# Reordering the hand-over between units of a chunked RWKV-7 scan: Gram halves together, turns between the W products

### Which function is being tuned?

```python
def rwkv7_scan(r, w, k, v, a, b):
    def step(state, inp):
        r_t, w_t, k_t, v_t, a_t, b_t = inp
        sa = jnp.einsum('bhvk,bhk->bhv', state, a_t)
        state = (state * w_t[:, :, None, :] + sa[..., None] * b_t[:, :, None, :]
                 + v_t[..., None] * k_t[:, :, None, :])
        y_t = jnp.einsum('bhvk,bhk->bhv', state, r_t)
        return state, y_t
    ...
```

### What was edited?

The blocks are renumbered: where block number was 4 x head + pair of chunks, it is now 4 x (pair // 2) + 2 x head + pair % 2 (`place`), so that the first Gram half fills banks 0 and 1, and blocks 0 to 3, of both heads, and the second half banks 2 and 3. The list `GRAM` goes. In TensorE's order both Gram halves stand back to back ahead of the product of state step 6, the two fix products follow each other, the first turning of `Lm` stands ahead of the product of step 7, and the four turns stand between the W products, with `y_mm` behind the second turn. In VectorE's order `klo` (`squares_low`) comes ahead of the second `missed`, both `fixed` and state step 7 come ahead of the third and fourth `within`, and state step 4 ahead of the first `inverse`. ScalarE's order follows, with `squares` ahead of `inverse_turned(0)`.

```diff
--- before.py
+++ after.py
@@ -225,7 +225,10 @@
 
         G4 = [slice(0, NQ // 2), slice(NQ // 2, NQ)]
         HALVES = (slice(0, CH), slice(CH, P))
-        GRAM = (0, 2, 1, 3)
+
+        def place(hh, cp):
+
+            return 4 * (cp // 2) + 2 * hh + cp % 2
 
         jv, hval = vec[:, V_JV:V_JV + NJ * J_N], vec[:, V_HVAL:V_HVAL + HALO]
 
@@ -504,10 +507,10 @@
                     act.activation(odd[:, :, 1, :], nat[par][HALVES[1], :, 0, :], ACT.Copy).then_inc(sem("vu_odd"), 1)
 
                 after_pair = it % 2 and it + 2 < NU
+                if nxt:
+                    squares(it + 1)
                 if end:
                     inverse_turned(0)
-                if nxt:
-                    squares(it + 1)
                 if after_pair:
                     lora_out(it + 2, 1)
                 if end:
@@ -523,22 +526,25 @@
                 chain_u(it - 2, 7)
                 if begin:
                     l_turned(0)
-                if it > 2 and par:
-                    y_evac((it - 3) // 2)
-                if begin:
                     turned(it, 0)
                 if end:
                     w_evac(0)
+                if begin:
+                    turned(it, 1)
+                if it > 2 and par:
+                    y_evac((it - 3) // 2)
+                if end:
                     w_evac(1)
                 if begin:
-                    l_turned(1)
-                    turned(it, 1)
+                    turned(it, 2)
                 if end:
                     w_evac(2)
+                if begin:
+                    l_turned(1)
+                if end:
                     w_evac(3)
                 if not begin:
                     break
-                turned(it, 2)
                 rt_evac(it, 0, 0)
                 turned(it, 3)
                 rt_evac(it, 0, 1)
@@ -877,12 +883,11 @@
 
                 def within(n):
 
-                    b = GRAM[n]
-                    qs = slice(2 * b, 2 * b + 2)
+                    qs = slice(2 * n, 2 * n + 2)
 
                     def both(k):
 
-                        own = ps[:, b, 0:2 * P].rearrange("p (q k s) -> p q k s", q=2, k=2)[:, :, k, :]
+                        own = ps[:, n, 0:2 * P].rearrange("p (q k s) -> p q k s", q=2, k=2)[:, :, k, :]
                         return own.unsqueeze(2).to_broadcast([P, 2, 2, CH])
 
                     low = bc(cm(C_LOW), 2).rearrange("p q (e s) -> p q e s", e=2)
@@ -907,10 +912,10 @@
                 if end:
                     missed(0)
                 chain_s(it - 2, 5)
+                if end and nxt:
+                    squares_low(it + 1)
                 if end:
                     missed(1)
-                if end and nxt:
-                    squares_low(it + 1)
                 if begin:
                     within(0)
                 if it == 0:
@@ -923,14 +928,12 @@
                     normed(1)
                 if end:
                     fixed(0)
+                    fixed(1)
                 if it == 0:
                     normed(2)
+                chain_s(it - 2, 7)
                 if begin:
                     within(2)
-                if end:
-                    fixed(1)
-                chain_s(it - 2, 7)
-                if begin:
                     within(3)
                 if it == 0:
                     for e in range(QCH):
@@ -955,12 +958,11 @@
                 for lev in range(NLEV):
                     if lev < NLEV - 1:
                         joint(lev + 1, 0)
-                    else:
-                        inverse(it, 0)
                     chain_s(pi, lev)
                     if lev < NLEV - 1:
                         joint(lev + 1, 1)
                     else:
+                        inverse(it, 0)
                         inverse(it, 1)
                     if nxt and lev == 0:
                         kk_unit(it + 1)
@@ -1085,8 +1087,8 @@
             scaled(0)
             for it in range(NU):
                 par = it % 2
-                for n, b in enumerate(GRAM):
-                    qs = slice(2 * b, 2 * b + 2)
+                for n in range(4):
+                    qs = slice(2 * n, 2 * n + 2)
                     pool.wait_ge(sem("am"), it * 4 + n + 1)
                     pool.tensor_tensor(Tr[par][:, qs, :], Tr[par][:, qs, :].bitcast(F32), bc(ident, 2), ALU.add).then_inc(sem("t0"), 1)
 
@@ -1357,33 +1359,33 @@
 
                 def w_mm(cp):
 
-                    pe.wait_ge(sem("xf"), pi * 2 + 2)
+                    pe.wait_ge(sem("xf"), pi * 2 + (2 if cp else 1))
                     need(pe, "wd", pi * NCP + cp - 1 if cp > 1 else 0)
                     b = 4 + cp % 2
                     for hh in range(2):
-                        mm(ps[HALVES[hh], b, 0:P], nat[pi % 2][:, cp, 1, HALVES[hh]], Xf[:, 4 * hh + cp, :])
+                        mm(ps[HALVES[hh], b, 0:P], nat[pi % 2][:, cp, 1, HALVES[hh]], Xf[:, place(hh, cp), :])
                     for hh in range(2):
-                        last = mm(ps[:, b, (1 + hh) * P:(2 + hh) * P], Km[pi % 2][:, 4 * hh + cp, :], Xf[:, 4 * hh + cp, :], start=False)
+                        last = mm(ps[:, b, (1 + hh) * P:(2 + hh) * P], Km[pi % 2][:, place(hh, cp), :], Xf[:, place(hh, cp), :], start=False)
                     last.then_inc(sem("wd_mm"), 1)
 
                 def am_mm(half):
 
                     pe.wait_ge(sem("scaled"), it * 3 + 3)
                     if end:
-                        pe.wait_ge(sem("tr"), pi * 2 + 2)
+                        pe.wait_ge(sem("tr"), pi * 2 + half + 1)
                     else:
                         pe.wait_ge(sem("s_ev"), QCH)
                     for i in range(4):
                         n, e = i // 2, i % 2
                         c = 4 * half + i
                         for hh, r in enumerate(HALVES):
-                            last = mm(ps[HALVES[e], 2 * hh + half, n * P:(n + 1) * P], ar[r, c * CH:(c + 1) * CH], kb[r, c, :, :].rearrange("p k t -> p (k t)"), start=(n == 0))
+                            last = mm(ps[HALVES[e], 2 * half + hh, n * P:(n + 1) * P], ar[r, c * CH:(c + 1) * CH], kb[r, c, :, :].rearrange("p k t -> p (k t)"), start=(n == 0))
                             if i == 3:
                                 last.then_inc(sem("am_mm"), 1)
 
                 def lt_mm(g):
 
-                    pe.wait_ge(sem("am"), it * 4 + 3 + g)
+                    pe.wait_ge(sem("am"), it * 4 + 2 + 2 * g)
                     for n, q in enumerate(range(4 * g, 4 * g + 4)):
                         last = pe.transpose(pairs(g)[:, n, 1, :], Lm[:, q, :], ident)
                     last.then_inc(sem("lt_mm"), 1)
@@ -1412,7 +1414,7 @@
 
                 def first_blocks(g):
 
-                    pe.wait_ge(sem("t0"), it * 4 + 3 + g)
+                    pe.wait_ge(sem("t0"), it * 4 + 2 + 2 * g)
                     pe.wait_ge(sem("lt"), it * 2 + g + 1)
                     if end:
                         pe.wait_ge(sem("wd"), pi * NCP + 3 + g)
@@ -1465,59 +1467,64 @@
                 if end:
                     miss(1)
                 chain_u(it - 2, 6)
+                if begin:
+                    am_mm(0)
+                    am_mm(1)
+                chain_s(it - 2, 6)
                 if nxt and it:
                     pe.wait_ge(sem("lora_ev"), min(it // 2 * 4 + (8 if par else 4), 2 * NU))
                     pe.wait_ge(sem("nat"), it * NCP)
                     need(pe, "bonus", (it + 1) // 2)
                     need(pe, "aro", 2 * (it // 2))
                     kk_sum(it + 1)
-                chain_s(it - 2, 6)
-                if begin:
-                    am_mm(0)
                 if not begin:
                     pe.wait_ge(sem("tr"), pi * 2 + 2)
                     out_tiles(0, OUT_A // 4)
                 if end:
                     fix(0)
+                if not begin:
+                    out_tiles(OUT_A // 4, OUT_A // 2)
+                if end:
+                    fix(1)
                 chain_u(it - 2, 7)
                 if not begin:
-                    out_tiles(OUT_A // 4, OUT_A // 2)
-                if begin:
-                    am_mm(1)
-                if end:
-                    fix(1)
+                    out_tiles(OUT_A // 2, OUT_A)
+                if begin and it:
+                    lt_mm(0)
                 chain_s(it - 2, 7)
-                if not begin:
-                    out_tiles(OUT_A // 2, OUT_A)
                 if it == 0:
 
                     pe.wait_ge(sem("own_mixed"), NOWN - G_TILE)
                     for e in range(QCH):
                         p_turn(e)
-                if begin:
+                if it == 0:
                     lt_mm(0)
-                if it == 0:
                     for e in range(QCH):
                         o_mm(e)
-                if it > 2 and par:
-                    y_mm((it - 3) // 2)
                 if begin:
                     need(pe, "nrm", it + 2 if it and nxt else 0)
                     turn(it, 0)
```

(17 more changed lines are left out.)

### What does the profiler show before the change?

The page is one execution under the profiler, slowest core; times in us unless marked ns, Lnnn a source line. Parts: engine busy times, 40 slices in busy tenths (PEclk is TensorE's granted clock), DMA queues, the critical chain, the costliest instruction groups (busy, mean ns, idle before and its releaser), DMA issues.

```text
span 650.4 us, 10896 instructions; the slowest of 8 cores (642.2 to 650.4 us)
## 1 busy us (share of the span) xinstructions
PE 583.8 (90%) x4183; PEld 499.1 (77%) x4183; DVE 422.7 (65%) x842; ACT 298.3 (46%) x539; POOL 179.4 (28%) x140
## 2 busy tenths in 40 slices
PE   0799999999848899998989989898999889999996
PEld 0698888789736678786877768687788779999995
DVE  2887877774597655767358564686245244888886
ACT  4555212113746754564556646463443146434441
POOL 0300311210147223341224314142200005454442
PEclk9999999999978989899899989999799999999999
DMA  8995688855200020000100001000020539999940
GB/s 252 332 329 174 176 263 274 259 184 205 97 1 0 10 65 2 1 10 1 65 1 2 2 0 65 2 2 1 5 95 1 194 128 306 337 334 342 334 164 32
DMA packets 16546, 82.03 MB, mean 126 GB/s; under 512 B 1648, under 2 KB 2416, under 8 KB 13680
## 3 DMA queue, kind: packets, MB, share of 16 engines
q1 hardware_dynamic: 16496, 81.34, 38.1%
HBM read 80.81 MB, written 0.52 MB: 125 GB/s over the span
## 4 chain that ended last, share of the span: by engine, by line
PE 69%; DVE 14%; DMA 8%; ACT 4%; issue 3%; SPq 0%; POOL 0%; DVEq 0%; ACTq 0%
PE ps L1115 65%; DMA adat<-adaw 5%; DVE junk L644 3%; DMA X<-xF 3%; PE ps L1197 3%; DVE sh L838 2%; DVE Tr L894 1%; DVE Lm L891 1%; PE ps L1388 1%; DMA wraw<-wpre 1%; DVE Xf L903 1%; DVE klo L717 1%; DVE Km L892 1%; DVE XR L845 1%; ACT L557 0%
## 5 line engine op out<-in xcount | busy, mean ns | idle before, releaser
L1115 PEld LDWEIGHTS ps<-h,slot 128*128 128x128 f32 x704 | 82.0, 190 | 3.6 <-issue 1.7
L1109 POOL TENSOR_TENSOR dlo<-slot,dhi 128x1024 fp32r<-128x1024 f32 x22 | 52.2, 2374 | 117.5 <-ACT dhi L597 117.5
L1115 PE MATMUL ps<-h,slot 128*128 128x130 f32 x704 | 82.5, 275 | 1.5 <-DVE h L1000 1.5
L644 DVE SCALAR_TENSOR_TENSOR junk<-adat,cond 128x1024 f32<-128x1024 f32 x40 | 64.1, 1602 | 17.7 <-DMA adat<-adaw 15.6
L876 DVE TENSOR_TENSOR Pm<-ps,con 128x256 fp32r<-128x256 f32 x80 | 33.7, 423 | 62.3 <-PE ps L1115 61.2
L467 ACT ACTIVATE XR<-ps 128x512 fp32r<-128x512 f32 x80 | 47.7, 598 | 32.3 <-PE ps L1115 31.9
L1115 PE MATMUL ps<-XR,Pm 128*128 128x256 f32 x320 | 56.2, 299 | 0.0
L1091 POOL TENSOR_TENSOR Tr<-Tr,con 128x256 fp32r<-128x256 f32 x32 | 23.3, 728 | 117.8 <-DVE Tr L894 117.8
L838 DVE SCALAR_TENSOR_TENSOR sh<-sh,pend,ps 64x64 f32<-64x64 f32 x128 | 35.6, 278 | 28.3 <-PE ps L1115 26.2
L1044 POOL TENSOR_TENSOR wlo<-wraw,whi 128x1024 fp32r<-128x1024 f32 x9 | 22.8, 2537 | 105.7 <-ACT whi L345 105.7
L1115 PE MATMUL ps<-HI,whi 128*128 128x512 f32 x144 | 45.9, 400 | 0.7 <-POOL wlo L1044 0.7
(11 more groups left out here) (237 smaller groups left out, 1317.0 us busy)
## 6 DMA issues: line engine op xcount, KB each, us to landing
slot<-wffn SPq DMA_DIRECT2D x22, 1536.0 KB, 26.0
adat<-adaw SPq DMA_DIRECT2D x40, 512.0 KB, 8.0
wring<-wown SPq DMA_DIRECT2D x5, 1024.0 KB, 7.0
wraw<-wpre SPq DMA_DIRECT2D x9, 512.0 KB, 6.9
X<-xF SPq DMA_DIRECT2D x4, 1024.0 KB, 12.0
adas<-adaw SPq DMA_DIRECT2D x8, 512.0 KB, 14.2
wo<-wout SPq DMA_DIRECT2D x4, 1024.0 KB, 6.0
con<-consts SPq DMA_DIRECT2D x1, 736.0 KB, 10.9
```

The source lines that it names most:

```text
L644: dve.scalar_tensor_tensor(out=junk[:, :], in0=adat[:, n % 4, :], scalar=1.0, in1=cond[:, :], op0=ALU.mult, op1=ALU.mult, accum_out=mod[:, ...
L1109: pool.tensor_tensor(dlo[:, f % 4, :], slots[f % RING][:, 2 * D:], dhi[:, f % 4, :].bitcast(F32), ALU.subtract).then_inc(sem("dlo"), 1)
L1115: return pe.matmul(dst, lhsT, rhs, start=start, stop=stop, skip_group_check=True)
```

### How long did it take before?

| what | value |
|---|---|
| time, median of 2 runs | 651.17 us (649.86 to 652.49) |
| profiled execution, its own time | 652.22 us |
| span of its slowest core (core 2) | 650.4 us |
| spans of the 8 cores | 642.2 to 650.4 us |
| mean granted TensorE clock, 8 cores | 0.948 to 0.973 |
| TensorE busy | 583.8 us (90%) |
| VectorE busy | 422.7 us (65%) |
| ScalarE busy | 298.3 us (46%) |
| GpSimd busy | 179.4 us (28%) |

### What happened to the run time?

The edit saved 5.3% of the run time.

The changed kernel takes 617.23 us (median), against 651.17 us before: 33.9 us less. The ratio is 0.9469, with a 95% interval of 0.9451 to 0.9487, which makes 34.6 us of 651.17. The medians are of all executions, the ratio of those in which neither die ran slower than the other. The profiled execution took 615.95 us, with cores between 611.2 and 614.1 us. The forecast was 634 us, with a range of 624 to 646 us: the direction holds and the gain is twice the one forecast.

A forecast was written before the change was run, and what follows sets the result against it. TensorE, waiting for VectorE at the hand-over between units, was taken as the bound. Order gives 15.5 us off 651.2 (635.7 us), a spared clock drop 1.7 us: 634 us, range 624 to 646 us.

The forecast's parts named there:

- What bounds the turn: Hand-over between units: TensorE waits for VectorE, 11.2 us for sh, 5.3 for masks, 3.1 for klo, 19.6 us in all.
- The sum by order: Hand-over turns: six full ones at about 2.4 us give 14.4 us, outer two some 1 us; 15.5 us off 651.2.
- the outer ones: The two turns outside the six full ones (units 2 to 7): some 1 us gained together.
- The laid-out order: Within a turn: first W product starts about 2.2 us earlier, about 2.7 us where y follows.
- The parts of the change: Hand-over: Gram halves first start the first mask about 1.3 us earlier; early klo, fix products and later masks also help.
- The masks moved behind step 7: VectorE in the turn: second-half masks, not needed until three W products later, move behind step 7; no separate size.
- the early klo: VectorE in the turn: klo made before the second miss is added, so its wait (3.1 us in all) goes.
- The clock: Behind one turn's idle stretch, clock at 0.63 then 0.50 costs 3.1 us; filling may spare one drop, 1.7 us taken.
- The way to the other side: Turns: thin work before drops, six further drops of 3.1 us, 654 us; chance 0.04 for slower by over 2%.

### Why was the prediction half right: the order was undersized, the clock nearly left out?

**Where the gain came from.** The change brought 34 us (651.17 to 617.23 us by the medians, ratio 0.9469). About two thirds of it come from TensorE waiting less for VectorE at the hand-over between units, and about 10 us are the low clock that these waits brought on. By the traces, the order of work gives 20.6 us from the first to the last W product and 3.1 us in the first hand-over ahead of it; the low clock had cost the eight cores 3.1 to 11.7 us, median 9.7. TensorE's order is the larger part of it. With its old order put back in both places, and everything else of the change kept, 13.6 of the 20.6 us came back, and clock drops returned on four of the eight cores. The other 7.0 us belong to the numbering and the orders of VectorE and ScalarE.

A turn, in what follows, is the time on TensorE from the second miss product to the second first block of the next doubling. `klo` is the low part of the squared keys, which VectorE makes and TensorE sums.

**What bounds the turn: right.** The prediction said that TensorE waits there for VectorE, for the state, the masks and klo. Before, these waits were 11.2, 5.3 and 3.1 us between 225 and 507 us, and with the start of the first turn, which that stretch leaves out, klo's were 4.2. After, they are 1.1, 0.5 and none. Outside the turns next to nothing moved: the seven stretches between them took 136.8 us together before and 136.7 after, and behind the last W product the slowest core of before took 148.6 us, and the same core takes 148.7 us after.

**The sum by order: right in kind, a third too small.** The prediction took 2.2 us for a turn without y, 2.7 us with y, and 1 us for the first and the last turn together, 15.5 us in all, where 23.7 us were measured. At full clock a turn without y went from 16.23 to 13.34 us, one with y from 18.96 to 14.96 us, and the first hand-over, booked among the outer ones, alone from 15.53 to 12.33 us. The six full turns gave 20.4 us and not 14.4. TensorE's listed waits show 18.4 us of the gain (from 22.2 to 3.8 us): nearly every wait went, where the prediction left some of each standing. The rest stands in the rows as shorter busy time (14.0 to 13.3 us in a turn without y) and was not taken apart. The laid-out order had moved the first W product 2.2 us ahead where it moved 2.8 us, and the y turn was undersized by 1.3 us, since y, placed behind two of the turns of operands, lost its wait of 0.54 us for the last state step as well.

**The parts of the change: partly wrong.** The Gram halves and fixes ahead of the turns were rightly taken as the core: with this order alone put back on TensorE, 8.4 us returned. The prediction saw no gain in putting turns between the W products. With that order alone put back the kernel took 628.1 us against 615.95 in the profiled executions: in a turn without y TensorE then reaches the second turning of `Lm` 0.6 us before VectorE has the last masks, in one with y it waits 0.9 us for the last state step, and the clock drops again. The masks moved behind step 7 and the early klo, which the prediction counted as gains, are worth nothing under the new order: with the first put back the ratio to before was 0.9475, with the second 0.9496, both within their intervals of the 0.9469 of the change. An early result on VectorE gains nothing once TensorE has enough other work ahead of its use. Under TensorE's old order it does gain: with that order put back and klo and its squares left early, no wait for klo came back.

**The clock: the step that failed most.** The prediction saw a y turn at 0.63 and 0.50 of full clock, at a price of 3.1 us there, and booked 1.7 us in all, for about half of one such drop spared. The price was right: that turn took 21.87 us on the core read and 18.95 us on a core that kept its clock. The number of drops was not. All drops in the turns went, and they had cost the eight cores 3.1 to 11.7 us, median 9.7. The prediction read one drop on one core and did not add them up over the turns, although the profile of before had them all: of the 48 turns behind the first (six on each core) 19 had one. That the drops come from TensorE's idle stretches, and are no accident of time, is shown by the kernel before with throw-away products in these waits: the same order, more work, a drop in none of these 48 turns, and a ratio of 0.9945 (0.9897 to 0.9993) even after paying some 3.8 us for the throw-away products. The Trainium skill says in "TensorE: Matmul & The Clock Gate", section "A second HAM failure mode: psum-queue depth-cycling", that frequent short idles between groups of products can make the clock alternate between its half and full rate. The traces agree: the waits for the state in these turns were at most 1.1 us long, and drops to 0.50 (1.2 GHz) followed.

**The way to the other side did not occur.** The prediction's strongest way to a slower kernel had thin stretches of work bring six further drops and 654 us. Filling the waits took all drops in the turns away. The two mechanisms were not independent, and both pointed the same way, so the range of 624 to 646 us was too high as a whole.

**What stays open.** Of the 7.0 us that the numbering and the orders of VectorE and ScalarE save under TensorE's old order, the waits for klo (4.2 us before, none with that order) and for the masks (5.3 to 1.7 us) tell the place, but no run parts the edits; the state step moved ahead of the first inverse and ScalarE's early squares were never put back alone. The clock is read from one profiled execution of each kernel. Ahead of the first turn the changed kernel is 1.6 us earlier in the mean of the cores; so, by 1.9 us, is the kernel before with throw-away products, whose order up to there is that of the kernel before, so this part is not laid to the change.

### What carries over to other kernels?

Where TensorE waits several times for a microsecond or less in a short stretch, count the waits twice: once as they stand, and once by the granted clock behind them, added up over all such stretches and looked at on every core. Price the low clock by the same turn on a core that kept its clock, since some of the low clock only replaces waiting. Work without dependences belongs ahead of each wait in the order of the engine that bounds the time. Whether a part of a reordering has worth can't be read from equal stretches in two traces, since it may hold only because the other part moved the work around it; put it back alone and look.

### What did the runs show of the hardware?

- The same turn with the same waits keeps its clock on one core and loses it on another: in the kernel before, the y turn at about 305 us ran at 1.00 on core 0 (18.95 us) and fell to 0.50 on core 2 (21.87 us). Idle stretches are needed for a drop here, but do not bring it each time: 19 of 48 turns had a drop, and none of 48 with the waits filled.
- Low clock in a stretch with waits cost less than its share of time: the last y turn of the kernel before lost 5.1 us by the granted clock on core 0 and took 21.24 us, 3.0 us more than the 18.25 us of core 3 at full clock, and two of core 3's waits, 0.59 and 0.54 us, were missing there.
- Eight cores with one program spread mainly by this: 263.3 to 271.9 us from the first to the last W product before, 239.6 to 239.7 us where no core drops.
- A product of 128 x 128 in f32, made as two instructions, took 0.24 us in a row of seven (1.70 us), and one made as a single instruction 0.12 us in a row of eight (0.93 us).
- On one chip, on which two variants of the changed kernel were profiled (klo made later again, and TensorE's old order in both places), all cores ran at 0.81 from about 505 us to the end, in the dense products of the FFN. The part behind the last W product took 165.4 to 166.3 us there, 17 us more than the 148.6 us of the kernel before and of the changed kernel, whose cores ran this part at 0.98 to 1.00.
